# Raw pieces in six more places of the ring, the last residual by a matmul, and four small reorderings

## What was changed

Four things, in the diff's order:

- The ring: the entry behind the keys (`W0 + 2 * PIECE`) holds two raw pieces where it held two high parts. The entry under the values and keys (`A0`) is split: its first two places hold high parts as before, its last two hold raw pieces from an earlier event (`k8` used) on. Two places under the masks (`HB0` to `Y0`) are lent for raw pieces once `rel8` has been computed, up to the sixth step of the values.
- The first key steps: the second turn of the own tokens moves into the second key step, and in step 1 the fourth turned tile (`tr4`) is split first.
- The residual of the last output chunk is added by a matmul with the identity into the accumulator, in the middle of that chunk; the squares and the final scaling read it from there. The final gain of that chunk is copied ahead, and the mean is formed in fewer steps.
- The last store of y is issued by ScalarE.

```diff
@@ -241,6 +241,7 @@
         stack = place("stack", [K8 + 2 * TS, T])
         ss2, r2, r2sq = place("ss2", [T, CH]), place("r2", [T, 1]), place("r2sq", [T, 1])
         ss3, r3, spare = place("ss3", [T, CH]), place("r3", [T, 1]), place("spare", [T, 4])
+        r3a = place("r3a", [T, 1])
         squares = place("squares", [T, N])
         rows, tail, m8 = place("rows_s", [5, 2 * TL + 3 * TS]), place("tail", [P, NG, 2 * HALO]), place("m8", [H, 1])
         memory = place("memory_s", [P, P + 1])
@@ -315,10 +316,12 @@
                 (D0, D1, 2, -HI, [], LAST["c1"]),
                 (D2, D3, 0, -R1, [], LAST["b0"]),
                 (XO0, XO1, 0, SLOT_OF["k", 3], [("own", 2), ("use", USE["xo2"] + 1)], SLOT_OF["out0", 0]),
-                (W0 + 2 * PIECE, W1, 2, LAST["k"], turned, LAST["out0"]),
+                (W0 + 2 * PIECE, W1, 0, LAST["k"], turned, LAST["out0"]),
                 (D0, D2, 0, SLOT_OF["v0", 0], [("mixed", 4)], LAST["out3"]),
                 (D2, D3, 0, SLOT_OF["v0", 4], [("conv_lo", 1)], always),
-                (A0, W0, 2, LAST["x1"], [("wide", WIDE_AT["score", ST // 2 - 1] + 1)], SLOT_OF["v0", 3] - 1),
+                (A0, A0 + 2 * PIECE, 2, LAST["x1"], [("wide", WIDE_AT["score", ST // 2 - 1] + 1)], SLOT_OF["v0", 3] - 1),
+                (A0 + 2 * PIECE, W0, 0, SLOT_OF["c1", 2], [("use", USE["k8"] + 1)], SLOT_OF["v0", 3] - 1),
+                (HB0, Y0, 0, SLOT_OF["x1", 1], [("use", USE["rel8"] + 1)], SLOT_OF["v0", 5] - 1),
                 (W0, W0 + 2 * PIECE, 0, LAST["b1"], [("sm", ST)], LAST["g0"]),
                 (X0, X0 + QUARTER, 0, at_mix(0), mixed_by(0), LAST["down0"]),
                 (X0 + QUARTER, X0 + 2 * QUARTER, 0, at_mix(1), mixed_by(1), LAST["g0"]),
@@ -439,7 +442,7 @@
                     load_values(0)
                     sp.dma_start(xo[0:T, :], x_own).then_inc(xo_in, 16)
                     sp.dma_start(xo[T:TH, :], x_slots[OWN0 - HALO:OWN0, :]).then_inc(halo_in, 16)
-            for n, done, count in ((0, y_act, 1), (CH - 1, y_ok, 1), (1, y_ok, 2), (2, y_act, 2)):
+            for n, done, count in ((0, y_act, 1), (CH - 1, y_ok, 1), (1, y_ok, 2)):
                 sp.wait_ge(done, count)
                 c = slice(n * N, (n + 1) * N)
                 sp.dma_start(y_d[:, c], yg[:, c]).then_inc(y_stored, 16)
@@ -583,7 +586,7 @@
                     ins = pe.transpose(bank(f"tr{k}")[:, t * P:(t + 1) * P], xr[:, k // 4, t, (k % 4) * P:(k % 4 + 1) * P], ident)
                 ins.then_inc(use_ready, 1)
 
-            def keys_of(k):
+            def keys_of(k, between=None):
 
                 n = SLOT_OF["k", k // KP]
                 whi, wlo = hi_of[n][:, k % KP], los[at_of[n]][:, k % KP]
@@ -604,6 +607,8 @@
                     ins = three(wide("K", h), whi[:, c], wlo[:, c])
                     if last:
                         ins.then_inc(wide_ready, 1)
+                if between:
+                    between()
                 if k % 4 == 0:
                     pe.wait_ge(vlo_ok, k // 4 + 1)
                     pe.wait_ge(vhi_ok, k // 4 + 1)
@@ -674,7 +679,6 @@
                         (own if chunk in ("q", "b0") else with_halo)(chunk, (n,))
 
                 if j == 0:
-                    turn_own(1)
                     turn_tokens(3)
                 pieces(0, 1)
                 if 0 < j < PIECES - 1:
@@ -713,7 +717,7 @@
                     pe.wait_ge(xo_in, 16)
                     pe.wait_ge(halo_in, 16)
                     turn_own(0)
-                keys_of(2 * j + 1)
+                keys_of(2 * j + 1, (lambda: turn_own(1)) if j == 0 else None)
                 between_keys(j)
             pe.wait_ge(keys_dve, 3)
             pe.wait_ge(keys_act, 4)
@@ -937,10 +941,14 @@
                 if k % PER == 0:
                     pe.wait_ge(hlo_ok, k // PER + 1)
 
+            def residual(k):
+                if k == FT // 2:
+                    pe.matmul(bank(f"down{CH - 1}")[0:T, :], ident[0:T, 0:T], x1[:, (CH - 1) * N:D], start=False, stop=False)
+
             for n in range(CH):
                 open_use(f"down{n}")
                 project(f"down{n}", [(bank(f"down{n}")[0:T, :], lambda k: hhi[:, k, :], lambda k: hlo[:, k, :], every)],
-                        turned if n == 0 else None)
+                        {0: turned, CH - 1: residual}.get(n))
 
         @block.scalar
         def _(act):
@@ -1042,11 +1050,14 @@
                     key_chunk_end(WITH_KEYS[j * GROUP - 1][0])
                 if j == PIECES - 1:
                     break
+                if j == 1:
+                    turned_high(4)
                 if j % 2:
                     values_high(2 * j + 2)
                 if j:
                     ahead(first + 6)
-                turned_high(2 * j + 2)
+                if j != 1:
+                    turned_high(2 * j + 2)
                 if j == 0:
                     own_high(0)
                     ahead(first + 2)
@@ -1244,17 +1255,23 @@
             act.wait_ge(sq2_ok, CH)
             for n in range(CH):
                 ahead(LAST[f"down{n}"] + AHEAD)
-                act.wait_ge(x2_ok, n + 1)
                 c = slice(n * N, (n + 1) * N)
                 if n:
                     act.wait_ge(sq3_ok, n)
-                act.activation(squares[:], yg[:, c], ACT.Square, accum_out=ss3[:, n:n + 1]).then_inc(sq3_ok, 1)
+                if n < CH - 1:
+                    act.wait_ge(x2_ok, n + 1)
+                    act.activation(squares[:], yg[:, c], ACT.Square, accum_out=ss3[:, n:n + 1]).then_inc(sq3_ok, 1)
+                else:
+                    src, _ = use(f"down{n}")
+                    act.activation(squares[:], src[0:T, :], ACT.Square, accum_out=ss3[:, n:n + 1]).then_inc(sq3_ok, 1)
             act.wait_ge(ms3_ok, 1)
             act.activation(r3[:], r3[:], ACT.Sqrt).then_inc(r3_ok, 1)
             act.wait_ge(r3_ok, 1)
             for n in (0, 2):
                 c = slice(n * N, (n + 1) * N)
                 act.activation(yg[:, c], yg[:, c], ACT.Copy, scale=r3[:]).then_inc(y_act, 1)
+            act.wait_ge(y_act, 2)
+            act.dma_start(y_d[:, c], yg[:, c]).then_inc(y_stored, 16)
             act.wait_ge(stored, 16 * 5)
 
         @block.vector
@@ -1398,11 +1415,14 @@
                 ahead(first + (4 if j else 1))
                 if j == PIECES - 1:
                     break
+                if j == 1:
+                    turned_low(4)
                 if j % 2:
                     values_low(2 * j + 2)
                 if j:
                     ahead(first + 6)
-                turned_low(2 * j + 2)
+                if j != 1:
+                    turned_low(2 * j + 2)
                 if j == 0:
                     own_float(0)
                     own_low(0)
@@ -1724,25 +1744,28 @@
             hidden_low(FCH - 1)
 
             by_gf = lambda n: wide("gf", n)[0:T, :]
-            for n in range(CH):
+            for n in range(CH - 1):
                 ahead(LAST[f"down{n}"] + AHEAD)
                 src, free = use(f"down{n}")
                 c = slice(n * N, (n + 1) * N)
                 tt(yg[:, c], src[0:T, :], x1[:, c], ALU.add).then_inc(x2_ok, 1)
                 dve.wait_ge(x2_ok, n + 1)
                 dve.sem_inc(free, 1)
-                if n < CH - 1:
-                    dve.wait_ge(sq3_ok, n + 1)
-                    wide_use("gf", n)
-                    ins = tt(yg[:, c], yg[:, c], by_gf(n), ALU.mult)
+                dve.wait_ge(sq3_ok, n + 1)
+                wide_use("gf", n)
+                ins = tt(yg[:, c], yg[:, c], by_gf(n), ALU.mult)
             link(ins)
+            link(dve.tensor_copy(yg[:, (CH - 1) * N:D], by_gf(CH - 1)))
             link(dve.tensor_reduce(r3[:], ss3[:, 0:CH - 1], AX.X, ALU.add))
+            link(ts(r3a[:], r3[:], 1.0 / D, EPS, ALU.mult, ALU.add))
+            ahead(LAST[f"down{CH - 1}"])
             dve.wait_ge(sq3_ok, CH)
-            link(tt(r3[:], r3[:], ss3[:, CH - 1:CH], ALU.add))
-            inverse_mean(r3[:], r3[:], D, ms3_ok)
+            link(ts(r3[:], ss3[:, CH - 1:CH], 1.0 / D, r3a[:], ALU.mult, ALU.add))
+            dve.reciprocal(r3[:], r3[:]).then_inc(ms3_ok, 1)
             dve.wait_ge(r3_ok, 1)
-            wide_use("gf", CH - 1)
-            stt(yg[:, c], yg[:, c], r3[:], by_gf(CH - 1), ALU.mult, ALU.mult).then_inc(y_ok, 1)
+            src, _ = use(f"down{CH - 1}")
+            c = slice((CH - 1) * N, D)
+            stt(yg[:, c], src[0:T, :], r3[:], yg[:, c], ALU.mult, ALU.mult).then_inc(y_ok, 1)
             c = slice(N, 2 * N)
             ts(yg[:, c], yg[:, c], r3[:], None, ALU.mult).then_inc(y_ok, 1)
```

## The program it belongs to

```python
xn = rmsnorm(x, n1g)
z = xn @ w_in
bg, cg, xt, q, k, v, o, ig, fg = split(z)          # columns
u = cg * xt                                        # (A) short convolution
conv = sum(pad[:, j:j + S] * conv_w[j] for j in range(3))
y_conv = rmsnorm(bg * conv, conv_g)
h, C1, n1, m1 = mlstm_chunked(q, k, v, li, lf, C0, n0, m0)   # (B) matrix memory, 4 heads
y_ml = sigmoid(o) * rmsnorm(h, ml_g)
x = x + concat([y_conv, y_ml]) @ w_out
hn = rmsnorm(x, n2g)
x = x + (silu(hn @ wg) * (hn @ wu)) @ wd
y = rmsnorm(x, final_norm_g)
```

## Where the time went without the edit

| | value |
|---|---|
| time, median of 2 | 734.25 us (734.17 to 734.32) |
| profiled execution: its own time | 736.89 us |
| its span, core 1 (slowest; the others 727.5 to 731.8) | 735.4 us |
| TensorE matmul busy | 697.5 us, 95% |
| VectorE busy | 565.3 us, 77% |
| ScalarE busy | 480.2 us, 65% |
| moved by DMA | 215.35 MB, mean 293 GB/s |
| chain that ended last | PE 63%, sync engine's queue 13%, DMA 11%, DVE 5%, issue 4%, ACT 2% |

### Its profile

One profiled execution on the slowest core, in us unless ns is written; L12 is line 12 of the kernel. 1 busy time (PEld: TensorE's weight loads), 2 busy tenths in 40 slices (PEclk: granted clock), 3 DMA queues, 4 the chain that ended last, 5 costly groups with the idle time before them and its releaser, 6 DMA issues.

```text
span 735.4 us, 11925 instructions; the slowest of 8 cores (727.5 to 735.4 us)
## 1 busy us (share of the span) xinstructions
PE 697.5 (95%) x3234; PEld 447.6 (61%) x3234; DVE 565.3 (77%) x660; ACT 480.2 (65%) x559; POOL 47.2 (6%) x94
## 2 busy tenths in 40 slices
PE   7899999999999999998999999999999899898985
PEld 4667767656788875555666666665555465465443
DVE  2675454687967777998999999987887877878784
ACT  3475454784455777777877777776767676666673
POOL 0007200050112300000000000000000000000000
PEclk9999999999999999999999999999999999999998
DMA  8988753694999799999999999999999999999991
GB/s 239 326 269 284 250 170 90 175 311 157 307 336 298 248 325 333 305 302 343 323 324 340 304 348 325 329 340 314 338 329 329 333 326 326 338 321 337 324 338 59
DMA packets 62433, 215.35 MB, mean 293 GB/s; under 512 B 6882, under 2 KB 9314, under 8 KB 62215
## 3 DMA queue, kind: packets, MB, share of 16 engines
q1 hardware_dynamic: 61114, 212.12, 89.4%
q10 hardware_dynamic: 1256, 2.47, 1.1%
HBM read 213.37 MB, written 1.20 MB: 292 GB/s over the span
## 4 chain that ended last, share of the span: by engine, by line
PE 63%; SPq 13%; DMA 11%; DVE 5%; issue 4%; ACT 2%; ACTq 0%; DVEq 0%
PE ps L534 14%; PE ps L535 14%; PE ps L536 14%; SPq L415 13%; DMA raw<-w_down 8%; PE ps L509 5%; DMA raw<-w_ffn 3%; DVE wlo L1271 3%; PE ps L598 2%; PE ps L599 2%; PE ps L600 2%; ACT whi L956 2%; PE ps L822 1%; PE ps L823 1%; PE ps L824 1%
## 5 line engine op out<-in xcount | busy, mean ns | idle before, releaser
L1271 DVE TENSOR_TENSOR wlo<-raw,whi 128x1024 fp32r<-128x1024 f32 x392 | 465.2, 1223 | 98.4 <-ACT whi L956 88.2
L956 ACT ACTIVATE whi<-raw 128x1024 fp32r<-128x1024 f32 x392 | 404.9, 1056 | 135.0 <-PE ps L536 36.8
L534 PE MATMUL ps<-whi,xn2hi 128*72 128x512 f32 x352 | 139.2, 396 | 7.1 <-DVE wlo L1271 7.0
L536 PE MATMUL ps<-wlo,xn2hi 128*72 128x512 f32 x352 | 138.5, 394 | 0.0
L535 PE MATMUL ps<-whi,xn2lo 128*72 128x512 f32 x352 | 138.4, 393 | 0.0
L534 PE MATMUL ps<-whi,hhi 128*72 128x512 f32 x176 | 71.3, 405 | 11.6 <-DVE wlo L1271 8.8
L534 PEld LDWEIGHTS ps<-whi,xn2hi 128*72 128x72 f32 x352 | 49.7, 141 | 44.5 <-issue 14.9
L535 PE MATMUL ps<-whi,hlo 128*72 128x512 f32 x176 | 70.6, 401 | 0.0
L536 PE MATMUL ps<-wlo,hhi 128*72 128x512 f32 x176 | 70.3, 400 | 0.0
L536 PEld LDWEIGHTS ps<-wlo,xn2hi 128*72 128x72 f32 x352 | 49.7, 141 | 31.6
L535 PEld LDWEIGHTS ps<-whi,xn2lo 128*72 128x72 f32 x352 | 49.8, 142 | 29.6
(11 more groups left out here) (330 smaller groups left out, 713.8 us busy)
## 6 DMA issues: line engine op xcount, KB each, us to landing
raw<-w_ffn SPq DMA_DIRECT2D x176, 512.0 KB, 18.4
raw<-w_down SPq DMA_DIRECT2D x88, 512.0 KB, 18.9
raw<-w_mix SPq DMA_DIRECT2D x48, 512.0 KB, 10.1
raw<-w_conv SPq DMA_DIRECT2D x48, 512.0 KB, 5.9
raw<-w_out SPq DMA_DIRECT2D x32, 512.0 KB, 12.4
xr<-x_slots SPq DMA_DIRECT2D x4, 1024.0 KB, 10.0
vraw<-w_kvg SPq DMA_DIRECT2D x4, 272.0 KB, 12.9
xo<-x_own SPq DMA_DIRECT2D x1, 576.0 KB
```

The source lines that it names most:

```text
L534: pe.matmul(out, hi(k), whi[:, kk, c], start=k == 0, stop=False)
L536: ins = pe.matmul(out, hi(k), wlo[:, kk, c], start=False, stop=k == last)
L956: act.activation(hi_of[piece][:], raws[at_of[piece]][:], ACT.Copy).then_inc(hi_ok, 1)
L1271: tt(los[j][:], raws[j][:], hi_of[piece][:].bitcast(F32), ALU.subtract).then_inc(lo_ok, 1)
```

## On the chip

Change in run time: +1.1%.

The changed kernel takes 742.4 us (median of 7; 741.81 to 744.48) where the kernel before takes 734.65 us beside it: 1.0111 times, 95% interval 1.0096 to 1.0126, that is about 8 us slower. Executions in which cores of a whole die ran slower are left out, for all kernels alike; ratios are against the kernel before on the same chip, since chips differ by some us.

A forecast was written before the change was run, and what follows sets the result against it. Transfers were taken to set the time from about 260 us to the end of the weights, TensorE before that. Terms 3.2 + 0.3 + 1.2 = 4.7 us off 734.25 gave 729.6 us, range 727.3 to 733.6.

The forecast's parts named there:

- the 3.2 us that the pair was to bring: Ring full for the last time near 258 us: two places behind the keys load two more pieces ahead, 3.2 us.
- the queue of the transfers waited only for used pieces and mixing steps and never for the split: Ahead of 260 us: transfers stop for want of places, 4.4 us lost, and never wait for the split.
- The case for a slower kernel: Values steps: ScalarE splits late, TensorE stalls about 0.7 us a step for eight steps, 736 us; no chance of its own.
- The four lent places: Under the values and masks: they expire for pieces before the values' sixth step and fill only earlier gaps, counted 0.
- they fall to a TensorE that is busy anyway: Ahead of 260 us: gaps filled by the lent places come while TensorE is busy throughout, so 0 gain.
- The end and the key steps: Tail with residual by matmul, one vector step fewer and last store on a second queue, 1.2 us; first key steps, 0.3 us.
- The DMA-bound stretch: From about 260 us to the weights' end, transfers set the time; DMA share 1.01 at 328 GB/s from 500 to 600 us.

## Afterwards

### Why the prediction was wrong

It said 729.6 us (727.3 to 733.6); the kernel takes 742.4 us, 1.0111 times the 734.65 us of before.

**The main cause.** ScalarE writes the high part of each piece of weights into a place of its own kind, and VectorE can split the piece only after that. The change turned the two such places behind the keys into places for raw pieces, as they come from memory. With this pair of places alone put back, the changed kernel took 0.9969 times the kernel before; with the pair alone changed, the kernel before took 1.0137 times. In the chunk x1 five places of high parts are left instead of seven, and ScalarE waits for TensorE to free one. VectorE, which has the split of x1's last piece in its program ahead of a small copy out of the accumulator (`arow`), waits with it (4.1 us). TensorE waits 2.0 us for that copy, and then 0.5 to 1.4 us for the rows made from it. At the end of the values the same shortage gives waits of 1.0 and 1.9 us. None of these four waits is there with the pair put back. Behind the first wait (in one core behind the first two) TensorE's granted clock falls to 0.50 in four of eight cores; in the slowest it was 0.94, 0.50 and 0.71 in the three stretches of 10 us from 160 to 190 us, which is 17 us at half the clock.

**The step that failed** is the 3.2 us that the pair was to bring: two more pieces loaded ahead, at 1.60 us each, when the ring of places is full for the last time near 258 us. The prediction counted a place only as room for transfers, and what it did before, as a place of high parts, it put at nothing in its sum. Its reasoning was that the queue of the transfers waited only for used pieces and mixing steps and never for the split. That was true and misleading: a high part's place bounds how far ScalarE and VectorE run ahead of TensorE, and that doesn't show among the queue's waits. It would have shown in the programs: how many places are left where VectorE is to be at the last piece of x1 before it copies `arow`. Nor were more pieces loaded at the time that the prediction named. From 240 to 260 us the transfer share in the slowest core was 0.35 and 0.71, where it had been 0.60 and 0.96. With extra matmuls in all four waits, so that the clock stayed up, the slowest core had moved 64.5 MB by 260 us, against 66.3 MB with the pair put back (over all cores 246 to 252 GB/s against 254 to 259 GB/s up to that time): 3.5 pieces fewer, 5.6 us at 1.60 us each, and the two kernels differ by about 5.5 us. How much of this the two raw places gave back is open: the waits sum to about as much (2.0 + 1.2 + 1.0 + 1.9 = 6.1 us), so it is little, but no run separates the two. The table also closes the pair earlier than the prediction says: with the last piece of the first output chunk, the 20th of 32 output pieces, and not with the last output chunk. In the slowest core of the changed kernel 17 of these transfers had been issued by 260 us, so the pair was open then for three more.

**The case for a slower kernel** in the prediction had the mechanism, late splits with two places fewer, but put it into the wrong place: 0.7 us in each of eight steps of the values, 736 us in all. (Eight times 0.7 us are 5.6 us: 735.2 us on top of its 729.6, 738.4 us if the 3.2 us fall away too.) TensorE is busy in full from 190 to 260 us, through nearly all of these steps. The waits stand at four points, three where a small result lies behind a split in the same queue and one for what is made from the first of them, and they sum to 5.4 us in the slowest core and 6.1 to 6.3 us where the clock was up, near the 5.6 us of the case; as the place is another, that is luck. The other half, the clock, wasn't in the case at all; and the range, which ended at 733.6 us, left out even its 736 us.

**The clock.** In the profiled execution of the changed kernel the four cores whose clock fell behind the first waits ended at 741.1, 742.0, 740.3 and 739.1 us, the four others at 734.8, 732.9, 734.4 and 734.6 us: 6.4 us between the means. (Three of the four others ran for 3.5 us at half the clock later, behind the last two waits.) With extra matmuls, their results unused, in all four waits the clock stayed up and the ratio was 1.0044 (1.0021 to 1.0068) instead of 1.0111, so the clock is worth about 5 us. The slowest core sets the time, and so a fall in half of the cores is enough. The Trainium skill, "TensorE: Matmul & The Clock Gate", in "What's actually happening", says that half rate is the gate's default state and that activity releases it; these runs agree, for with filled waits the clock was 1.00 in every core.

**The four lent places**, two under the values and two under the masks, counted as 0: they brought about 1.5 us (with the pair put back the changed kernel took 0.9969 times the kernel before, with the lent places undone as well 0.9989 times; the intervals just touch). The step "they fall to a TensorE that is busy anyway" was too strict. From 150 to 200 us the transfer share was 0.95 with them and 0.82 without, and of these 6.5 us of transfers only 1.8 us were given back by 290 us. A likely reason, not tested, is that a piece in a lent place leaves a regular place for a later one until it is used, so that the lead lasts longer than the last piece that may enter.

**The end and the key steps**, counted as 1.2 us for the residual by a matmul and the shorter mean and 0.3 us for the earlier turning: the end was nearly right in the trace, 1.4 us less from the last matmul to the end of the span. The two together, alone on the table of before, gave 0.8 us (0.0 to 1.5), so the times neither confirm nor refute the sum of 1.5.

**The DMA-bound stretch** was read rightly: from 500 to 600 us the share is 1.00 at 331 GB/s, as before.

### What to carry to other kernels

Before a buffer is given from one use to another, count what is left for the old use at each point where an in-order engine has small work queued behind it. Here the cost turned up as a wait of a third engine, at that small work and not at the buffer. Neither a busy share of 95% in TensorE nor a DMA queue that never waits for a stage showed that the stage had room to spare. Where TensorE has a new wait in a program of all cores, look at the granted clock of every core behind it, since the slowest one sets the time.

### What the runs showed of the hardware

- The clock fell behind short waits. In the changed kernel it fell in cores 3 to 5 about 1 us after a wait of 2.0 us, and in core 2 after two waits of 2.0 and 1.4 us; with the first wait filled it fell in cores 3 to 6, 2 to 3 us after a wait of 1.2 us. With the pair alone changed in the kernel before it fell in cores 0 to 3 and for a shorter time in 4 and 6. The other cores ran the same program with about the same waits and stayed at 1.00 from 160 to 190 us.
- It stayed low though TensorE worked: in core 3 of the changed kernel it was at 0.50 for 17 us, to 186 us, and TensorE was idle for 0.5 us of them.
- At half the clock TensorE also frees the ring more slowly: in core 3 the DMA share went down to 0.17 from 180 to 190 us, in a kernel that the transfers bound later on.
- Matmuls on a block of zeros, their result unused, in all four waits held the clock at 1.00 in all eight cores.
